# The delta rule's `co`, `ce`, `s16c` and what follows, 1.2 units later in the timetable

## Chip, cores, metric

The kernel runs on the 8 cores of one Trainium2 chip, one prompt sequence and 16 sample sequences per core. The metric is the device time in microseconds of the slowest core, as the median of several executions.

## What is computed

One layer of a hybrid decoder: an RG-LRU branch and a gated delta rule branch on the same normalised input, merged and projected. The change lies in the delta rule. Per head, with a state `S` of 128 x 128, the prompt of 2048 tokens is worked in chunks:

```python
for _ in range((C - 1).bit_length()):
    Tinv = Tinv + jnp.einsum('nbhij,nbhjk->nbhik', Tinv, P)
    P = jnp.einsum('nbhij,nbhjk->nbhik', P, P)
u = jnp.einsum('nbhij,nbhjv->nbhiv', Tinv, vc * bc[..., None])
w = jnp.einsum('nbhij,nbhjk->nbhik', Tinv, kb * jnp.exp(gc)[..., None])
...
def step(S, xs):
    q_i, k_i, u_i, w_i, a_i, gl_i = xs
    v_new = u_i - jnp.einsum('bhck,bhkv->bhcv', w_i, S)
    o_i = jnp.einsum('bhck,bhkv->bhcv', q_i, S) + jnp.einsum('bhij,bhjv->bhiv', a_i, v_new)
    S = S * jnp.exp(gl_i)[..., None, None] + jnp.einsum('bhck,bhcv->bhkv', k_i, v_new)
    return S, o_i
```

After it the output is scaled by its root mean square, by a gain and by a gate.

## The kernel before, in words

Three stages follow each other: normalisation and gate rows (to about 120 us), the delta rule (to about 970 us), then RG-LRU and the output projections. The delta-rule stage runs over 20 segments `k`: four head pairs times five token segments, four of 512 prompt tokens and a short one of 128 sample tokens (`k % 5 == 4`). A full segment has two units `x` of two chunks of 128 tokens each (`cc`), for both heads.

Three strands of work run at the same time, a few segments apart:

- **Input work** of segment k: projections `proj` (PE, L1009), copies `zcd` (VectorE, L1198) and `zca` (ScalarE, L1330), convolutions `conv` (PE, L1024), `silu` (ScalarE, L1349), squares `sqr` (GpSimd, L926), sums `ssum`, decays `dec` with `dexp` and `rs` (ScalarE, exponentials and logarithms).
- **The ladder**, which inverts the triangular matrix: `tr`, `gram` with `qa` (VectorE, L1210 and L1213), `pt`, `d1`, then levels 2 to 7 of `lz` (PE, L1091 and L1095), `ly` (VectorE, L1234), `lb` (ScalarE, L1380, or `lbd` on VectorE), `lx` (PE, L1103), `lxe` (ScalarE, L1385, or `lxed` on VectorE, L1228), and at the end `uw`, `ub`, `wc`. One slot of the ladder is 2.4 units; the second unit stands 1.2 units after the first.
- **The chain** over chunks: `cs` multiplies by the state (PE, L1126 and L1129); `cv` makes the new values `vn` (VectorE, L1249); `qc` copies the query part (ScalarE, L1419); `co` has the products that need the new values, state update and output (PE, L1137 and L1139); `ce` adds them to the float state and makes the output (VectorE, L1260 and L1268); `s16c` copies the state to bfloat16 for the next `cs` (GpSimd, L975). After the second chunk of a unit the output is normalised: `os` (ScalarE, squares, L1407), `orr` (VectorE, L1276), `ors` (ScalarE, logarithm and exponential, L1413 and L1415), `on` (VectorE, L1284), `ont` (PE, L1147), `go` (VectorE, L1293).

The order is set by a timetable in `gdn_order`: each task is put at a time in abstract units, all tasks are sorted by it, and each of the five engines walks the same sorted list and issues its own tasks. The times wait for nothing; they only fix the order in each engine's queue. What is really waited for are semaphores, which name the producing task. A queue runs in its order, so a task whose input is late holds up everything behind it. Chunks of the chain stand 9 units apart. `next_burst` moves the normalisation to the next group of exponentials of the input work, so that ScalarE changes its function table less often; `post` puts its tasks.

PSUM banks 0 and 1 go in turn to `proj`, `conv`, `ssum`, `dec` and `ont`, each of which waits until the reader of the task two before has finished. Banks 2 to 5 are the ladder's, 6 and 7 the chain's. `freed(u)` is the `co` of a unit's second chunk: it releases one of four buffers of `kdec` and `aqk`, or one of three of `wT` and `ub`, to a later unit.

Of the kernel before, what the change touches and what calls it, by code (L numbers as in the profile page):

```python
# [52 lines left out]
def levels(k):  # L53

    return 7 if k % 5 < 4 else 3


def gdn_order():

    when = []

    def put(t, *task):
        when.append((t, len(when), task))
    starts, burst = [], []
    tp = tc = th = 0.0
    ends = [(0.0, 0.0)] * 3
    for k in range(20):
        full = k % 5 < 4  # L70
        half = (0, 1) if full else (0,)
        tp = max(tp, ends[-3][1] - 4.0)
        f = 1.0 if full else 0.55
        burst.append(tp + (28.2 if full else 16.2))
        tc = max(tc, tp + 36.0 * f, ends[-2][1] - (8.0 if k % 5 != 1 else 1.0))
        th = max(th, tc + 1.2 * (len(half) - 1) + 2.4 * (2 * levels(k) + 1 if full else 7))
        starts.append((tp, tc, th))
        tp += 36.0 * f
        tc = starts[-1][1] + 1.2 * (len(half) - 1) + 2.4 * (2 * levels(k) + 1 if full else 7)
        th += 36.0  # L80
        ends.append((tc, th))

    def next_burst(t):

        return min([b for b in burst if t < b < t + 14.0] + [t + 14.0]) if t < burst[-1] else t

    def busy(t):

        return any(b - 1.4 <= t <= b + 3.2 for b in burst)

    def post(t, last, k, x):

        put(t, "ors", k, x)
        t = max(t + 2.2, last + 0.6)
        put(t, "on", k, x)
        put(t + 1.8, "ont", k, x)
        put(t + 2.4, "go", k, x)
        return t + 1.8

    for t, task in ((-0.9, "zs"), (-0.8, "beta"), (-0.2, "soft"), (0.4, "g"), (4.9, "cum"), (5.2, "gexp"), (5.4, "split")):  # L100
        put(t, task, 0)
    for i in range(6):
        put(9.3 + 0.8 * i, "rtr", 0, i)
        put(9.4 + 0.8 * i, "rcp", 0, i)
    for b in range(5):
        put(16.0 + 2.1 * b, "stt", 0, b)
        put(16.6 + 2.1 * b, "stc", 0, b)
    last = 0.0
    for k in range(20):
        s = k % 5  # L110
        full = s < 4
        f = 1.0 if full else 0.55
        tp, tc, th = starts[k]
        half = (0, 1) if full else (0,)

        gap, late = (4.3, 2.1) if full else (2.4, 1.2)
        for n, (hh, j) in enumerate(((0, 1), (1, 1), (0, 0), (1, 0), (0, 2), (1, 2))):
            t = tp + gap * n
            put(t, "proj", k, hh, j)
            put(t - 0.6, "zin", k, hh, j)  # L120
            put(t + 1.9 * f, "zcd" if j == 0 else "zca", k, hh, j)
            if s < 3:
                put(t + 2.6, "hs", k, hh, j)
            t += gap + (late if n < 5 else 0.0)
            put(t, "conv", k, hh, j)
            t += 1.2 if full else 0.6
            put(t, "silu", k, hh, j)
            if j < 2:
                put(t + 0.7, "sqr", k, hh, j)
        for hh in range(2):  # L130
            t = tp + (30.0 + 3.4 * hh if full else 17.4 + 1.2 * hh)
            put(t, "proj", k, hh, 3)
            put(t + (2.0 if full else 1.2), "silu", k, hh, 3)

        if s == 4:
            for n, (hh, j) in enumerate(((0, 1), (1, 1), (0, 0), (1, 0), (0, 2), (1, 2), (0, 3), (1, 3))):
                put(tp + (2.4 * n + 2.0 if j < 3 else 19.5 + hh), "wld", k // 5 + 1, hh, j)
                if j < 3 and k < 19:
                    put(tp + 2.4 * n + 4.6, "dcv", k // 5 + 1, hh, j)

        t = tp + (24.9 if full else 13.7)
        put(tp, "rows", k)
        put(t, "ssum", k)
        put(t + 0.8, "ssc", k)
        t = tp + (26.8 if full else 15.4)
        for x in half:
            put(t + 0.8 * x, "dec", k, x)
            put(t + 1.4 + 1.4 * x, "dexp", k, x)
            put(t + 4.0 + 2.6 * x, "lms", k, x)
        put(t + 2.1, "rs", k)  # L150
        put(t + 3.2, "lam", k)

        e = 2.4
        for x in half:
            t = tc + 1.2 * x
            put(t, "tr", k, x)
            put(t + 0.5, "ktc", k, x)
            put(t + 0.5, "vrc", k, x)
            put(t + 1.2, "kgd", k, x)
            put(t + e, "gram", k, x)  # L160
            put(t + e + 0.6, "qa", k, x)
            put(t + e + 1.5, "y0", k, x)
            put(t + 2 * e, "pt", k, x)
            put(t + 2 * e + 0.5, "ptc", k, x)
            put(t + 3 * e, "d1", k, x)
            put(t + 3 * e + 0.5, "d1e", k, x)
            t += 4 * e
            for lv in range(2, levels(k) + 1):
                put(t, "lz", k, x, lv)
                put(t + 0.5, "ly", k, x, lv)  # L170
                if lv < levels(k):
                    put(t + 0.6, "lbd" if busy(t) else "lb", k, x, lv)
                t += e
                if lv < levels(k) - 1:
                    put(t, "lx", k, x, lv)
                    put(t + 0.5, "lxed" if busy(t) else "lxe", k, x, lv)
                    t += e
            put(t, "uw", k, x)
            put(t + 0.5, "ub", k, x)
            put(t + 0.6, "wc", k, x)  # L180

        if full:
            for c in range(4):
                t = th + 9.0 * c
                x, cc = c // 2, c % 2
                if (s, c) == (0, 0):
                    put(t - 0.5, "s00", k)
                put(t, "cs", k, x, cc)
                put(t + 0.5, "cv", k, x, cc)
                put(t + 0.6, "qc", k, x, cc)  # L190
                put(t + 1.4, "co", k, x, cc)
                put(t + 1.9, "ce", k, x, cc)
                put(t + 2.7, "s16c", k, x, cc)
                if cc == 1:
                    put(t + 3.4, "os", k, x)
                    put(t + 6.0, "orr", k, x)
                    last = post(next_burst(t + 6.5) + 0.7, last, k, x)
        else:
            for hh in range(2):
                t = th + (20.0 if k < 19 else 12.0) * hh  # L200
                put(tc if hh == 0 else t - 7.0, "sq", k, hh)
                put(t, "s1", k, hh)
                put(t + 1.6, "s1c", k, hh)
                put(t + 2.2, "s2", k, hh)
                put(t + 2.8, "sv", k, hh)
                put(t + 3.3, "sc", k, hh)
                put(t + 3.4, "s3", k, hh)
                put(t + 3.9, "so", k, hh)
                for q4 in range(4):
                    put(t + 2.5 + 2.0 * q4, "km", k, hh, q4)  # L210
                    put(t + 4.6 + 2.0 * q4, "s4", k, hh, q4)
                    put(t + 5.2 + 2.0 * q4, "s5", k, hh, q4)
            t = th + (20.0 if k < 19 else 12.0) + 4.5
            put(t, "os", k, 0)
            put(t + 2.5, "orr", k, 0)
            last = post(next_burst(t + 3.0) + 0.7, last, k, 0)
    return [task for t, i, task in sorted(when)]
# [42 lines left out]
class K:  # L260
# [386 lines left out]
    def phase_gdn(self, ph, first):  # L647
        nc, sb, sig = self.nc, self.sb, self.sig
        order = gdn_order()
        V = self.vecs  # L650

# [1279 lines left out]
```

How the kernel before makes its waits and increments, by code:

```python
    def wait_ge(self, sig, value):  # L47
        if value > self.seen.get(sig, 0):
            self.e.wait_ge(sig.sem, sig.base + value)
            self.seen[sig] = value
# [378 lines left out]
        def sp(e, q):  # L429
            for i in range(NT):
                q.wait_ge(x16s, i - NB + 1)
                xin[i % NB].up(e.dma_start(out=xt[i % NB][:], in_=self.xsrc(i)), 16)
                if i == 0:
                    vecs_in.up(e.dma_start(out=self.vecs[:], in_=self.vecs_d), 16)
                elif i == 3:
                    loaded.up(e.dma_start(out=alog[:], in_=self.alog_d.broadcast_to([128, 8])), 16)
                    loaded.up(e.dma_start(out=self.dtb[:], in_=self.dtb_d.broadcast_to([128, 8])), 16)
            q.wait_ge(x16s, NT - 2)
            st_in.up(e.dma_start(out=st_c[:, D:D + 3072], in_=self.sgc), 16)
            st_in.up(e.dma_start(out=st_c[:, 0:D], in_=self.slc), 16)
            st_in.up(e.dma_start(out=st_h[:], in_=self.slh), 16)
            for a in range(2):
                q.wait_ge(rcp, 3 * a + 3)
                row_out.up(e.dma_start(out=self.grow_d[a], in_=gst[a][:]), 16)
            q.wait_ge(row_out, 32)
# [3 lines left out]
            def tri(t, sels):  # L449
                made.up(e.memset(t[:], 1.0))
                for pat, op, base, cm in sels:
                    q.wait_ge(made, made.n)
                    made.up(e.affine_select(out=t[:], in_=t[:], pattern=pat, compare_op=op, fill=0.0, base=base,
                                            channel_multiplier=cm))
```

## Time and profile before

| | us |
|---|---|
| median of 3 runs | 1510.27 (1509.12 to 1511.39) |
| the profiled execution | 1514.58 |
| its span, slowest core (core 2) | 1513.0 |
| spans of the cores | 1498.2 to 1513.0 |
| PE busy / VectorE / ScalarE / GpSimd | 1245.1 / 806.5 / 794.9 / 587.4 |

How it is read: the page gives busy time by engine and in 40 slices of the span. The view of waits adds up, by line, how long an engine stood idle ahead of an instruction and whose result ended that. The timeline gives the instructions of a stretch in order; the bracket at the end of a row is the idle time ahead of it on its engine and what ended it.

### The profile page before, as it was taken

The numbers are of one execution on the slowest core, as the hardware profiler recorded it, in microseconds if no ns is written. First come the engines' busy times: TensorE is split into PE (matmuls) and PEld (weight loads), VectorE is DVE, ScalarE is ACT, GpSimd is POOL, SyncE is SP. The second block draws the span as 40 slices with busy tenths as digits, with TensorE's granted clock in tenths as the row PEclk, the third lists the DMA queues.
The fourth block names the chain that finished last, engine by engine and source line by source line (L and its number), as shares of the span: only waits on it lengthen the run. The fifth ranks groups of instructions, "written<-read, shape, count | busy, mean of one in ns | idle before, by whom it ended". The sixth has DMA issues, their size and how long they took to land. (4 is left out here: it accounts for less than half of the span.)

```text
span 1513.0 us, 29897 instructions; the slowest of 8 cores (1498.2 to 1513.0 us)
## 1 busy us (share of the span) xinstructions
PE 1245.1 (82%) x8988; PEld 773.2 (51%) x9102; DVE 806.5 (53%) x1584; ACT 794.9 (53%) x1770; POOL 587.4 (39%) x884
## 2 busy tenths in 40 slices
PE   4799777788877798877888875697887799999996
PEld 3456565565555565554565564443343344544443
DVE  6436666346667356666456576357677631212235
ACT  6456656456657456656356563186776711111156
POOL 4244462435462434462444351223323322322146
PEclk9999998889999889989889986599998899999998
DMA  7500021011022020031020041101001123331077
GB/s 214 116 2 3 2 42 46 5 57 30 2 38 49 6 71 17 1 46 42 12 79 2 2 85 30 59 15 29 15 15 29 25 46 57 58 54 29 1 227 270
DMA packets 46886, 72.81 MB, mean 48 GB/s; under 512 B 3924, under 2 KB 25660, under 8 KB 46556
## 3 DMA queue, kind: packets, MB, share of 16 engines
q0 software_dynamic: 12096, 23.63, 10.3%
q1 hardware_dynamic: 34636, 47.26, 10.2%
q8 instruction: 80, 1.31, 0.4%
q14 instruction: 74, 0.61, 0.1%
HBM read 75.35 MB, written 19.15 MB: 62 GB/s over the span
## 5 line engine op out<-in xcount | busy, mean ns | idle before, releaser
L1009 PE MATMUL ps<-s_xn,s_w 128*128 128x512 bf16 (+1 forms) x1212 | 264.7, 361 | 42.5 <-ACT s_gzb L1330 10.1
L1009 PEld LDWEIGHTS ps<-s_xn,s_w 128*128 128x128 bf16 x1280 | 114.6, 102 | 145.6 <-issue 60.9
L1234 DVE TENSOR_TENSOR s_gpy<-ps,s_gpy 128x512 bf16<-128x512 f32 (+1 forms) x200 | 134.1, 677 | 97.4 <-PE ps L1091 96.0
L1024 PE MATMUL ps<-s_gzb,s_gdg 128*128 128x512 f32 (+1 forms) x480 | 137.5, 412 | 8.7 <-ACT s_gkq L1349 2.8
L1568 PE MATMUL ps<-s_xn,s_w 128*128 128x512 bf16 (+1 forms) x624 | 138.2, 368 | 5.4 <-PEq L848 4.5
L1855 DVE SCALAR_TENSOR_TENSOR s_mt<-s_ms,ps 128x512 f32<-128x512 f32 (+1 forms) x80 | 48.3, 608 | 173.4 <-PE ps L1792 173.3
L1830 ACT ACTIVATE s_ms<-ps 128x512 f32<-128x512 f32 (+1 forms) x80 | 42.2, 534 | 187.1 <-PE ps L1792 173.5
L1792 PE MATMUL ps<-s_xn,s_w 128*128 128x512 bf16 (+1 forms) x626 | 124.0, 350 | 0.7
L1091 PE MATMUL ps<-s_gpy,s_gpt 128*128 128x128 bf16 x784 | 82.9, 232 | 34.8 <-ACT s_gpy L1385 20.6
L926 POOL TENSOR_TENSOR s_gsq<-s_gkq 128x512 bf16<-128x512 bf16 (+1 forms) x80 | 73.0, 913 | 99.1 <-ACT s_gkq L1349 99.0
L1737 POOL TENSOR_TENSOR s_merged<-s_mt 128x512 bf16<-128x512 f32 (+1 forms) x40 | 44.1, 1104 | 173.1 <-DVE s_mt L1855 172.5
L1380 ACT CAST s_gpt<-ps 128x512 bf16<-128x512 f32 x132 | 76.6, 583 | 53.5 <-PE ps L1095 52.3
L1568 PEld LDWEIGHTS ps<-s_xn,s_w 128*128 128x128 bf16 x640 | 58.3, 103 | 74.9 <-issue 28.7
L1024 PEld LDWEIGHTS ps<-s_gzb,s_gdg 128*128 128x128 f32 x480 | 84.4, 206 | 21.9 <-issue 11.7
L1792 PEld LDWEIGHTS ps<-s_xn,s_w 128*128 128x128 bf16 x640 | 58.1, 99 | 61.9 <-issue 2.6
L1091 PEld LDWEIGHTS ps<-s_gpy,s_gpt 128*128 128x128 bf16 x784 | 54.8, 104 | 57.3 <-issue 49.0
L1385 ACT CAST s_gpy<-ps 128x512 bf16<-128x512 f32 x103 | 59.6, 588 | 38.5 <-PE ps L1103 38.2
L1546 POOL TENSOR_TENSOR s_lm<-s_la 128x1024 f32<-128x1024 f32 (+1 forms) x16 | 32.0, 1999 | 114.3 <-ACT s_la L1619 60.1
L1095 PE MATMUL ps<-s_gpt,s_gpy 128*128 128x128 bf16 x648 | 69.6, 235 | 0.0
L1249 DVE SCALAR_TENSOR_TENSOR s_gvn<-ps,s_gnl,s_gub 128x128 bf16<-128x128 f32 x128 | 38.8, 345 | 51.2 <-PE ps L1126 51.1
L975 POOL CAST s_s<-s_s 128x256 bf16<-128x256 f32 x64 | 25.9, 405 | 102.8 <-DVE s_s L1260 102.5
L1580 PE MATMUL ps<-s_lzb,s_ldg 128*128 128x512 f32 (+1 forms) x160 | 46.7, 416 | 22.6 <-DVE s_lxf L1633 22.6
(272 smaller groups left out, 2849.4 us busy)
## 6 DMA issues: line engine op xcount, KB each, us to landing
s_w<-winr POOLq DMA_DIRECT2D x64, 256.0 KB, 5.1
s_xt<-xp SPq DMA_DIRECT2D x16, 512.0 KB, 5.5
s_xn<-xp SPq DMA_DIRECT2D x16, 512.0 KB, 6.7
yp<-s_xn SPq DMA_DIRECT2D x16, 512.0 KB, 4.4
o_sgs<-s_s SPq DMA_DIRECT2D x28, 256.0 KB, 2.2
s_w<-wbl POOLq DMA_DIRECT2D x8, 256.0 KB, 7.4
s_w<-wbg POOLq DMA_DIRECT2D x8, 256.0 KB, 8.1
s_wout<-wout POOLq DMA_DIRECT2D x1, 2048.0 KB, 15.7
```

Of the source, the lines that this page charges most:

```text
L926: S[nm].up(e.tensor_tensor(out=v3(sqb[hh][j][:, 0:ntok(k)]), in0=c, in1=c, op=ALU.mult))
L1009: i = e.matmul(self.bank(b, 0, c1 - c0), lhsT=W[hh][j][:, kk, :], rhs=self.xn[:, kk, c0:c1], start=(kk == 0), stop=(kk == KC - 1))
L1024: i = e.matmul(dst, lhsT=dg[hh][j][:, i4, :], rhs=src, start=(i4 == 0), stop=(i4 == 3))
L1091: i = e.matmul(self.bank(half(x, 0), b * 128, b * 128 + 128), lhsT=pt[x][rd][:, b, :], rhs=py[x][rd][:, b, 1, :], start=True, stop=True)
L1095: i = e.matmul(self.bank(half(x, 1), b * 128, b * 128 + 128), lhsT=py[x][rd][:, b, 0, :], rhs=pt[x][rd][:, b, :], start=True, stop=True)
L1234: S[nm].up(e.tensor_tensor(out=py[x][lv % 2][:, 0:n, 1, :], in0=v3(self.bank(half(x, 0), 0, n * 128)), in1=py[x][(lv - 1) % 2][:, 0:n, 1, ...
L1380: S[nm].up(e.copy(out=pt[x][lv % 2][:, 0:n, :], in_=v3(self.bank(half(x, 1), 0, n * 128))))
L1385: S[nm].up(e.copy(out=py[x][lv % 2][:, 0:n, 0, :], in_=v3(self.bank(half(x, 0), 0, n * 128))))
L1568: ins = e.matmul(self.bank(b, 0, c1 - c0), lhsT=W[0][j][:, k, :], rhs=self.xn[:, k, c0:c1], start=(k == 0), stop=(k == KC - 1))
L1580: ins = e.matmul(dst, lhsT=dg[g % 2][:, t, :], rhs=src, start=(t == 0), stop=(t == 3))
L1792: i = e.matmul(self.bank(2 * j + u % 2, 0, c1 - c0), lhsT=t[:, k, :], rhs=src[j][:, k, c0:c1], start=(k == 0), stop=(k == KC - 1))
L1855: v_t.up(e.scalar_tensor_tensor(out=o[u % 2][:, 0:w], in0=t[u % 2][:, 0:w], scalar=1.0, in1=self.bank(4 + 2 * j + u % 2, 0, w), op0=ALU.ad ...
```

## The change

In the chain of a full segment, `co`, `ce`, `s16c` and `os` stand 1.2 units later relative to their `cs`, `orr` 0.9 and the base time of the rest of the normalisation 0.7 units later. `cs`, `cv` and `qc` keep their times, as do the short segments. No instruction, buffer or semaphore wait is added or taken away.

```diff
@@ -188,13 +188,13 @@
                 put(t, "cs", k, x, cc)
                 put(t + 0.5, "cv", k, x, cc)
                 put(t + 0.6, "qc", k, x, cc)
-                put(t + 1.4, "co", k, x, cc)
-                put(t + 1.9, "ce", k, x, cc)
-                put(t + 2.7, "s16c", k, x, cc)
+                put(t + 2.6, "co", k, x, cc)
+                put(t + 3.1, "ce", k, x, cc)
+                put(t + 3.9, "s16c", k, x, cc)
                 if cc == 1:
-                    put(t + 3.4, "os", k, x)
-                    put(t + 6.0, "orr", k, x)
-                    last = post(next_burst(t + 6.5) + 0.7, last, k, x)
+                    put(t + 4.6, "os", k, x)
+                    put(t + 6.9, "orr", k, x)
+                    last = post(next_burst(t + 7.2) + 0.7, last, k, x)
         else:
             for hh in range(2):
                 t = th + (20.0 if k < 19 else 12.0) * hh
```

## Rows read from the trace of the kernel before

**Rows 1.** The page: PE's busy time, and the granted clock in 40 slices.

```profile
PE 1245.1 (82%) x8988; PEld 773.2 (51%) x9102; DVE 806.5 (53%) x1584; ACT 794.9 (53%) x1770; POOL 587.4 (39%) x884
PEclk9999998889999889989889986599998899999998
```

**Rows 2.** PE's waits, 120 to 945 us (total, times, longest), and the `co` line.

```profile
PE ps L1091 <- ACT s_gpy L1385: 20.6, 12, 4.0
PE ps L1137 <- DVE s_gvn L1249: 20.4, 24, 2.3
...
PE ps L1103 <- DVE s_gpy L1234: 8.6, 10, 1.5
...
PE ps L1091 <- DVE s_gpy L1234: 5.7, 8, 1.1
...
PE ps L1126 <- POOL s_s L975: 1.3, 1, 1.3
...
L1137 PE MATMUL ps<-s_gvn,s_gkd x128: 216/219/314, 124.7 to 938.0; 128*128 128x128 bf16 x128
```

**Rows 3.** Timeline near 402 us (start, duration, engine, line): `cv`, `co`.

```profile
402.16 0.60 DVE L1249 SCALAR_TENSOR_TENSOR s_gvn<-ps,s_gnl,s_gub 128x128 bf16<-128x128 f32 x2
...
402.91 0.27 PE L1137 MATMUL ps<-s_gvn,s_gkd 128*128 128x128 bf16 x2 [0.41 <-DVE s_gvn L1249]
```

**Rows 4.** Timeline near 383 us: `on`, SiLU, `co`, projection; and `co` at 874.80 us.

```profile
382.33 0.68 DVE L1284 TENSOR_TENSOR s_gon<-s_got,s_gss 128x512 bf16<-128x512 f32 x1
...
383.67 0.60 ACT L1349 ACTIVATE s_gdn_out<-ps 128x512 bf16<-128x512 f32 x1
383.68 0.27 PE L1137 MATMUL ps<-s_gvn,s_gkd 128*128 128x128 bf16 x2 [1.40 <-DVE s_gvn L1249]
...
384.66 1.67 PE L1009 MATMUL ps<-s_xn,s_w 128*128 128x512 bf16 x7
...
874.80 0.27 PE L1137 MATMUL ps<-s_gvn,s_gkd 128*128 128x128 bf16 x2 [1.62 <-DVE s_gvn L1249]
```

**Rows 5.** Timeline: ladder waits for `ly` at 240, near 465 and at 917 us.

```profile
240.38 0.38 PE L1103 MATMUL ps<-s_gpy,s_gpt 128*128 128x128 bf16 x4 [1.46 <-DVE s_gpy L1234]
...
464.69 0.61 DVE L1260 SCALAR_TENSOR_TENSOR s_s<-s_s,s_eglb,ps 128x128 f32<-128x128 f32 x2 [0.18 <-PE ps L1139]
...
465.72 0.69 DVE L1234 TENSOR_TENSOR s_gpy<-ps,s_gpy 128x512 bf16<-128x512 f32 x1
...
466.56 0.38 PE L1103 MATMUL ps<-s_gpy,s_gpt 128*128 128x128 bf16 x4 [1.44 <-DVE s_gpy L1234]
...
917.16 0.38 PE L1091 MATMUL ps<-s_gpy,s_gpt 128*128 128x128 bf16 x4 [1.12 <-DVE s_gpy L1234]
```

**Rows 6.** Timeline, 404 to 415 us: ScalarE's table loads and SiLU, PE behind them.

```profile
404.44 1.28 ACT L1413 ACT_TABLE_LOAD   x1
...
406.26 1.28 ACT L1349 ACT_TABLE_LOAD   x1
...
407.55 0.60 ACT L1349 ACTIVATE s_gkq<-ps 128x512 bf16<-128x512 f32 x1
...
409.93 0.59 PE L1091 MATMUL ps<-s_gpy,s_gpt 128*128 128x128 bf16 x4 [3.00 <-ACT s_gpy L1385]
...
414.95 2.40 PE L1009 MATMUL ps<-s_xn,s_w 128*128 128x512 bf16 x8 [0.47 <-ACT s_gkq L1349]
```

**Rows 7.** Windows: length, busy PE, PEld, DVE, ACT, POOL, granted clock, DMA share, GB/s.

```profile
410.00:412.00 2.00, 2.00 (x11) 1.81 (x12) 0.76 (x2) 1.41 (x4) 0.00 (x0) 0.50 0.00 0
```

**Rows 8.** Timeline at 268 us: a projection that waits for SiLU.

```profile
268.47 1.89 PE L1009 MATMUL ps<-s_xn,s_w 128*128 128x512 bf16 x8 [0.56 <-ACT s_gkq L1349]
```

**Rows 9.** Timeline near 934 us: `on` ahead of `cv`, and `co`.

```profile
933.03 0.69 DVE L1284 TENSOR_TENSOR s_gon<-s_got,s_gss 128x512 bf16<-128x512 f32 x1 [0.77 <-ACT s_gss L1415]
...
934.39 0.37 PE L1137 MATMUL ps<-s_gvn,s_gkd 128*128 128x128 bf16 x2 [2.16 <-DVE s_gvn L1249]
```

**Rows 10.** Timeline at 826 us: `on` beside a GpSimd multiply.

```profile
825.70 1.58 DVE L1284 TENSOR_TENSOR s_gon<-s_got,s_gss 128x512 bf16<-128x512 f32 x1
```

## The prediction

> **What bounds the kernel now.** I read the page first: TensorE (PE) busy 82%, the other engines at most 53%, and a granted clock that dips in the left half of the slices [rows 1]. The slices count both clock levels as busy, so a busy PE is partly a slow PE. The change touches only the delta-rule stage, about 120 to 970 us, so I read next who made PE wait there [rows 2]. None is large against the stage: it is an interlock of four in-order queues, and PE loses time where an operation stands in its queue before its input is there. Two waits lead: a ladder product on ScalarE's copy (20.6 us, 12 times), and L1137, the `co` product, on the `cv` result (20.4 us, 24 times). The second is what the change addresses. The reader should see that `co` comes 64 times, and waits visibly in 24.
>
> I then put the sorted task list beside the timeline. The first and last `co` stand at 74.6 and 761.0 in timetable units and start at 124.7 and 938.0 us [rows 2], so one unit is about 1.18 us and the shift of 1.2 units about 1.4 us.
>
> **What the change does to the queues.** No instruction is added or removed, no semaphore wait is new, no DMA moves except the four state stores, which wait for the moved `ce` and whose end nobody is near. Only orders change. Sorting the list with the new times: on PE 55 of 64 `co` move, in 34 of them past a projection or convolution, in most past a ladder product. On VectorE 50 of 64 `ce` fall behind a `ly`, `qa` or `ssc`. On ScalarE `os` falls behind a ladder copy, SiLU or other work in 27 of 36 cases and `ors` in 18 of 36. On GpSimd 22 of 64 `s16c` fall behind `zin`, `sqr` or `y0`. The next `cs` stands 9 units after the last one, the bfloat copy 3.9 instead of 2.7, so some 5 units (6 us) remain. The one wait of `cs` on that copy (1.3 us) is in the drained end of the stage [rows 2]. The ring buffers that `co` frees are asked for at least 6.6 units later. So the recurrence itself has cover; it would cost its full 1.4 us per chunk if those 5 units were not there.
>
> **A. Plain `co` stalls.** At 402 us: `cv` starts at 402.16, takes 0.60, and `co` starts at 402.91 after 0.41 idle [rows 3]. The other unit's `lz` stands right behind it and has its inputs; in the new order it runs in that gap. Of the 20.4 us, 9.9 us belong to six chunks under B and 2.8 us to the two last chunks under F. The remaining 16 stalls hold 7.7 us. Three are of 1.0 to 1.7 us. I take three quarters, since some work pulled forward meets its next wait: 5.8 us; bounds 2 and 7.7.
>
> **B. Six stalls with `ont` behind `co`** (first 1.40, fifth of the kind 1.62 us) [rows 4]. Here `on` stands ahead of `cv` on VectorE and is done at 383.0. The new order is `ont`, `lz`, projection, `co`. The projection shares its bank with one that SiLU reads from 383.67 for 0.60, so it starts at about 384.3 instead of 384.66: 0.4 us back out of 1.40. The one at 828 us is longer and gives 1.1; three of the second kind I take at 0.2. Sum 2.5 us; bounds 1 and 6.
>
> **C. Ladder behind `ce`.** The four operations of `ce` (two from 464.69, then two more) stand ahead of `ly`, which starts at 465.72; the following `lx` waits 1.44 us [rows 5]. In the new order this `ly` is ahead of `ce`, and `lx` can follow about 1.4 us earlier; the next level gains 1.2. Seven such waits, 1.04 to 1.46 us each (first at 240.38, last at 917.16), hold 8.6 us of the 14.3 us of the two rows that name this releaser [rows 2, 5]. Here no projections fill PE, so the gain survives: four fifths, 6.9 us; bounds 3 and 10.
>
> **D. Table loads of ScalarE, in three places.** At 404.44 the queue is load, two `ors` operations, load, SiLU, `os`, then the ladder's `lxe`; PE stands for 3.00 us until it, and the granted clock is 0.50 (the 1.2 GHz level) in 410 to 412 us [rows 6, 7]. In the new order SiLU and `lxe` are ahead of `ors` and `os`. Worked forward: conv done 404.5, SiLU to 405.1, `lxe` to 405.9, so `lz` need not wait. But the second load then stands ahead of the next SiLU (about 412.7, SiLU to 413.3), and the projection that needs its bank starts at about 413.35 instead of 414.95 [rows 6]. So 1.6 us remain of 3.0, and about 0.5 us because it then runs at the upper clock: 2.1 us each, 6.3 us; bounds 0 and 12.
>
> **E. Pairs of loads that only change places with a SiLU**, six places. Three are even by the same working. In the three of the kind at 262 us SiLU comes first and idles some 0.35 us for its convolution; the projection that is released at 268.47 us would start 0.35 us later [rows 8]. Loss 1.0 us; bounds a gain of 3 and a loss of 5. Over the whole list the switches between table sets go from 76 to 74.
>
> **F. The drained end.** At 933 us `on` sits ahead of `cv` on VectorE and waits 0.77 us, then takes 0.69; `co` stalls 2.16 us [rows 9]. In the new list `cv` is first. Gain 1.4 us; bounds 0 and 2.
>
> **G. `co` behind a projection or convolution.** In 34 chunks the shifted product can now be stuck behind an operation that waits for its bank, with `ce` at the head of VectorE's queue. The trace of before has no such case. Lower bound: a gain of 0.1 us each, since PE work is pulled forward. Upper bound: one full `ce` (1.2 us, four operations) returned to the ladder each, 41 us. I take 0.1 us loss each, 3.4 us, close to the lower end, since what follows `ce` there is mostly work that needs a later PE product anyway.
>
> Sum: 5.8 + 2.5 + 6.9 + 6.3 - 1.0 + 1.4 - 3.4 = 18.5 us. The profiled execution took 1514.6 us (span 1513.0 and 1.6 around it) and would take 1496.1. It is 4.3 us above the median of the runs, so the median goes to about 1491.8; I say 1492, 1.2% faster. What follows the stage starts earlier by the same amount.
>
> **Rivals.**
> 1. *Joined queues* (same or a little faster): what PE gains is waited for at the next operation, as in D where 3.0 became 1.6. If only a quarter of the gains survives, 21.9 us become 5.5, less the 3.4 of G: 2 us, so 1508. For it: ScalarE is fully busy through 404 to 409 us. Against: the seven waits of C are not covered by other work. Chance 0.07.
> 2. *Blocked `ce`* (slower): G at its place, the VectorE queue from `ce` on. It decides from 0.64 us per chunk on (the 18.5 + 3.4 = 21.9 us of the other parts over 34 chunks). At 1.0 us each: 34 - 21.9 = 12 us slower, 1522. For it: VectorE would now wait with `zcd` and `ly` behind it. Against: those need products that stand behind `co` on PE as well. Chance 0.08.
> 3. *Collision of `on` with GpSimd*: 21 of 36 `on` operations move by 0.7 unit. Beside a GpSimd multiply one took 1.58 us instead of the usual 0.69 [rows 9, 10]. If all 21 did so, 0.89 x 21 = 18.7 us of VectorE time would eat the gain: 1510. Chance 0.04, for only a few moved ones meet GpSimd's long multiplies. The Trainium skill ("SBUF — State Buffer", section "SBUF: two separate sides") says that a VectorE operation with two SBUF inputs and a reading GpSimd operation lock each other out of a shared port for a whole instruction. By that rule the collision is real and its number depends on the new alignment; the trace agrees in this one instance.
> 4. *More than summed* (faster): each closed gap also ends a stretch at the 1.2 GHz level, as at 410 us, and D and C reach their upper bounds: 12 + 10 + 7.7 + 6 = 36 us less 3.4, 1478. Chance 0.14.
>
> My forecast case has 0.67. It spans 1483 to 1502. The range of 8 in 10 reaches on to half of rival 4 and to rival 1: 1479 to 1508. A measurement of this kernel can tell about 0.2% (3 us) from no change. Faster by more than that: 0.67 + 0.14 + about 0.03 of rival 1 = 0.84; within: 0.07; slower: 0.09, rival 2 and a part of rival 3.
>
> **What would show it.** A: PE's wait of L1137 for L1249 falls from 20.4 to under 8 us. B: `ont` waits instead, about 1 us a time. C: PE's waits for L1234 behind `co` fall by 6 us or more. D: the 3.0 us waits on the ScalarE copy near 409.9, 631.9 and 856.7 us are gone and the clock stays up after them. E: SiLU's waits near 268 us keep their size. F: no 2 us stall of `co` near the end. G: VectorE's idle time ahead of `ce` (L1260) grows, by less than the ladder loses. The forecast is wrong if the stage does not end 15 to 20 us earlier, or if PE's waits reappear at projections and `ly`.

## The result, and the profile after

The changed kernel takes 1489.19 us in the median, the kernel before 1510.68 us on the same chip. The ratio is 0.9864, with a 95% interval of 0.9848 to 0.9879: 1.4% faster, some 21 us. The forecast was 1492 us. The profiled execution took 1490.32 us (1514.58 before). Executions in which the cores of one die ran at a visibly lower granted clock are left out of every median and ratio in this document.

The page after, with the lines that answer to [rows 1]: the span, busy times, and the granted clock in 40 slices.

```profile
span 1488.7 us, 30009 instructions; the slowest of 8 cores (1478.2 to 1488.7 us)
PE 1243.7 (84%) x9102; PEld 761.3 (51%) x9102; DVE 807.3 (54%) x1584; ACT 788.5 (53%) x1768; POOL 585.6 (39%) x884
PEclk9999999789999999999899985699998999999998
```

The span is 24.3 us shorter than 1513.0. The busy times are almost the same, so the same work stands closer together. The clock line has fewer slices below 9 in its left half than in [rows 1]. The stage's windows (on each kernel cut at the same chunks, ends at 970 and 946 us) give PE idle 170.8 us before and 152.3 after, so 18.5 of the gain are idle time that went. PE busy fell from 679.2 to 673.7 us. The split is rough: in this stretch the trace of before has 1092 records of projection products (L1009), that of after 1151, and time without its record counts as idle, so (an estimate from the gaps around them) some 5 us of the 18.5 belong to the second number. All eight cores together are a better measure, since there about as many records are missing on both sides (5869 and 5873 PE records in the mean). From 120 us to 30 us behind the last state copy, the mean core takes 842.8 us before and 821.1 after; PE idle is 167.3 and 151.0, PE busy 675.4 and 670.1, at a mean granted clock of 0.897 and 0.908. So of 21.7 us, 16.3 are idle time, and 5.3 are the same products run with more of the time at the upper clock level.

Who makes PE wait, after, over the whole span (total us, times, longest). First the lines that answer to [rows 2], then four that the change made large or left.

```profile
PE ps L1091 <- ACT s_gpy L1385: 13.1, 18, 2.1
...
PE ps L1091 <- DVE s_gpy L1234: 5.2, 8, 1.1
PE ps L1103 <- DVE s_gpy L1234: 2.7, 9, 0.9
...
PE ps L1137 <- DVE s_gvn L1249: 1.9, 3, 0.8
...
PE ps L1126 <- POOL s_s L975: 0.8, 1, 0.8
```

```profile
DVE s_s L1260 <- PE ps L1139: 27.4, 21, 4.0
...
PE ps L1009 <- ACT s_gkq L1349: 17.4, 9, 2.3
...
ACT s_gjk L1407 <- DVE s_got L1268: 13.5, 14, 2.2
...
PE ps L1147 <- DVE s_gon L1284: 10.0, 10, 1.9
```

The same view of the kernel before has these values for them:

```profile
DVE s_s L1260 <- PE ps L1139: 28.6, 38, 2.9
...
ACT s_gjk L1407 <- DVE s_got L1268: 10.0, 12, 2.2
...
PE ps L1009 <- ACT s_gkq L1349: 3.9, 7, 0.9
...
PE ps L1147 <- DVE s_gon L1284: 1.9, 3, 0.9
```

The `co` stall (L1137) is all but gone: 20.4 to 1.9 us. The two L1234 lines fell from 14.3 to 7.9 us, the ladder's wait for the ScalarE copy from 20.6 to 13.1. Against that, `ont` (L1147) now waits for `on` ten times, 8.1 us more in all, and a projection waits for a SiLU nine times, 17.4 us instead of 3.9. These six lines add up to 18.5 + 6.4 + 7.5 - 8.1 - 13.5 = 10.8 us; the other 7.7 of the 18.5 us lie in many small lines, the missing records among them.

How early the recurrence is shows where the time came from. The GpSimd copy of the state (L975) starts 3.3 us earlier in the first chunk of k = 5 (350.38 us), 10.3 at k = 10 (565.41), 15.5 at k = 15 (781.59), 20.1 at (17, 1, 1) (895.89) and 23.6 at the last chunk. That is 1.2 us per k on average, spread over the whole stage (3.3, 7.0 and 5.2 us in the first three stretches of five k), and 3.5 us in the drained end.

### The profile page after: what moved, and what is told of

It is laid out like the page before. It is cut to its first block and busy times, and to the rows that moved or that the text cites. A ratio compares the mean times of both kernels' runs of the same rounds, so it can differ in the third digit from the quotient of the medians.

```text
span 1488.7 us, 30009 instructions; the slowest of 8 cores (1478.2 to 1488.7 us)
## 1 busy us (share of the span) xinstructions
PE 1243.7 (84%) x9102; PEld 761.3 (51%) x9102; DVE 807.3 (54%) x1584; ACT 788.5 (53%) x1768; POOL 585.6 (39%) x884
## 3 DMA queue, kind: packets, MB, share of 16 engines
q1 hardware_dynamic: 34636, 47.26, 10.3%
## 5 line engine op out<-in xcount | busy, mean ns | idle before, releaser
L1009 PE MATMUL ps<-s_xn,s_w 128*128 128x512 bf16 (+1 forms) x1280 | 283.6, 368 | 43.6 <-ACT s_gkq L1349 17.4
L1009 PEld LDWEIGHTS ps<-s_xn,s_w 128*128 128x128 bf16 x1280 | 115.1, 103 | 155.6 <-issue 72.4
L1234 DVE TENSOR_TENSOR s_gpy<-ps,s_gpy 128x512 bf16<-128x512 f32 (+1 forms) x200 | 132.7, 676 | 77.5 <-PE ps L1091 76.6
L1568 PE MATMUL ps<-s_xn,s_w 128*128 128x512 bf16 (+1 forms) x640 | 140.2, 368 | 3.9 <-PEq L848 3.9
L1024 PE MATMUL ps<-s_gzb,s_gdg 128*128 128x512 f32 (+1 forms) x480 | 134.4, 405 | 7.7 <-DVE s_gzb L1198 4.5
L1792 PE MATMUL ps<-s_xn,s_w 128*128 128x512 bf16 (+1 forms) x640 | 125.1, 349 | 0.0
L1091 PE MATMUL ps<-s_gpy,s_gpt 128*128 128x128 bf16 x784 | 79.1, 225 | 24.6 <-ACT s_gpy L1385 13.1
L1091 PEld LDWEIGHTS ps<-s_gpy,s_gpt 128*128 128x128 bf16 x784 | 51.7, 100 | 46.4 <-issue 37.2
L975 POOL CAST s_s<-s_s 128x256 bf16<-128x256 f32 x64 | 25.4, 396 | 115.9 <-DVE s_s L1260 115.9
L1095 PE MATMUL ps<-s_gpt,s_gpy 128*128 128x128 bf16 x648 | 66.1, 226 | 0.0
```

Source lines behind the costliest of these rows:

```text
L1009: i = e.matmul(self.bank(b, 0, c1 - c0), lhsT=W[hh][j][:, kk, :], rhs=self.xn[:, kk, c0:c1], start=(kk == 0), stop=(kk == KC - 1))
L1024: i = e.matmul(dst, lhsT=dg[hh][j][:, i4, :], rhs=src, start=(i4 == 0), stop=(i4 == 3))
L1091: i = e.matmul(self.bank(half(x, 0), b * 128, b * 128 + 128), lhsT=pt[x][rd][:, b, :], rhs=py[x][rd][:, b, 1, :], start=True, stop=True)
L1095: i = e.matmul(self.bank(half(x, 1), b * 128, b * 128 + 128), lhsT=py[x][rd][:, b, 0, :], rhs=pt[x][rd][:, b, :], start=True, stop=True)
L1234: S[nm].up(e.tensor_tensor(out=py[x][lv % 2][:, 0:n, 1, :], in0=v3(self.bank(half(x, 0), 0, n * 128)), in1=py[x][(lv - 1) % 2][:, 0:n, 1, ...
L1568: ins = e.matmul(self.bank(b, 0, c1 - c0), lhsT=W[0][j][:, k, :], rhs=self.xn[:, k, c0:c1], start=(k == 0), stop=(k == KC - 1))
```

## The experiments

Each kernel is the kernel before with the edit shown, unless said otherwise. The waits quoted are those of the whole span. Ratios are to the kernel before on the same chip, with 95% intervals.

### One part alone

**Only `co` later.**

```diff
-                put(t + 1.4, "co", k, x, cc)
+                put(t + 2.6, "co", k, x, cc)
```

> Only co moves (1.4 to 2.6), so only TensorE's order changes; ce, s16c, os and the rest keep their places. My terms: A and B (stalls of co at cv) come back, 5.8 + 2.5 = 8.3 us, less G (co behind a projection or convolution while ce still heads VectorE's queue), 3.4 us and more, since here ly also stays behind the late ce: 3 to 8 us faster. Rival, the gain is of the clock and of PE's own order: more than 15 us faster from this alone. Rival, blocked ce: slower than before, because ce stands on VectorE while its co is now behind a ladder product or a projection.

Measured: 1560.24 us against 1508.88, ratio 1.0347 (1.0326 to 1.0368). The waits, in the same form as above:

```profile
DVE s_s L1260 <- PE ps L1139: 90.0, 59, 4.4
ACT s_gjk L1407 <- DVE s_got L1268: 37.2, 23, 2.8
...
PE ps L1091 <- DVE s_gpy L1234: 18.4, 14, 1.9
PE ps L1103 <- DVE s_gpy L1234: 17.9, 19, 2.6
...
PE ps L1137 <- DVE s_gvn L1249: 1.1, 2, 0.6
```

The `co` stall went as in the whole change, and the kernel became 52 us slower. `ce` kept its place and now waits at the head of VectorE's queue for the late product (28.6 to 90.0 us). The ladder's additions stand behind it (14.3 to 36.3 us of PE's time). This is rival 2's mechanism, at 0.8 us per chunk (52/64). The forecast of 3 to 8 us faster missed: it took `co` to be movable without its reader.

**Only `ce` later.**

```diff
-                put(t + 1.9, "ce", k, x, cc)
+                put(t + 3.1, "ce", k, x, cc)
```

> Only ce moves (1.9 to 3.1), so only VectorE's order changes. My term C: ly runs ahead of ce, 6.9 us; PE's stalls of co at cv stay near 20 us. Expected 5 to 8 us faster. Rival, the two moves need each other: with co in its old place the ladder product of the other unit is late anyway and this gives under 2 us.

Measured: 1531.03 us, ratio 1.0154 (1.0134 to 1.0174).

```profile
ACT s_gjk L1407 <- DVE s_got L1268: 33.4, 19, 4.2
...
PE ps L1137 <- DVE s_gvn L1249: 21.2, 25, 2.3
...
DVE s_s L1260 <- PE ps L1139: 9.8, 5, 2.9
```

VectorE waits less for the product, but `os` on ScalarE has kept its place and now waits for `ce` (10.0 to 33.4 us). The blocked head has moved one queue on. `s16c` kept its place too, and GpSimd waits 136.8 us for `ce` instead of 102.5, but `cs` waits for that copy only 2.5 us in all, and the next run, which moves `s16c` along, still loses.

**The chain without what follows it:** `co`, `ce` and `s16c` later.

```diff
-                put(t + 1.4, "co", k, x, cc)
-                put(t + 1.9, "ce", k, x, cc)
-                put(t + 2.7, "s16c", k, x, cc)
+                put(t + 2.6, "co", k, x, cc)
+                put(t + 3.1, "ce", k, x, cc)
+                put(t + 3.9, "s16c", k, x, cc)
```

> co, ce and s16c move, the normalisation (os, orr, ors, on, ont, go) keeps its places. My terms A + B + C - G = 5.8 + 2.5 + 6.9 - 3.4 = 11.8 us faster; PE's wait of co at cv falls to a few us. Rival, all of the gain is here: 20 us or more. If the parts add up, this is e1 and e2 together.

Measured: 1526.01 us, ratio 1.0113 (1.0083 to 1.0143). `os` waits:

```profile
ACT s_gjk L1407 <- DVE s_got L1268: 41.1, 22, 4.2
```

Its timeline (start, duration, engine, line, idle before) has one of these waits, of 2.80 us:

```profile
390.25 0.60 DVE L1268 SCALAR_TENSOR_TENSOR s_got<-s_gqs,s_egc,ps 128x128 f32<-128x128 f32 x2
...
391.00 0.31 ACT L1407 ACTIVATE s_gjk<-s_got 128x128 bf16<-128x128 f32 x1 [2.80 <-DVE s_got L1268]
...
392.19 0.57 ACT L1349 ACTIVATE s_gdn_out<-ps 128x512 bf16<-128x512 f32 x1
...
393.59 0.27 PE L1126 MATMUL ps<-s_s,s_gwT 128*128 128x128 bf16 x2 [0.78 <-ACT s_gwT L1393]
```

ScalarE stands idle for 2.8 us, and a SiLU and the copy that the next chunk's `cs` needs come after it. `cs` then waits too. 11.8 us faster was forecast.

**Only the ScalarE tasks later:** `os`, and `ors` through an argument of its own; `on`, `ont` and `go` stay.

```diff
-    def post(t, last, k, x):
-        put(t, "ors", k, x)
+    def post(t, last, k, x, ors=None):
+        put(t if ors is None else ors, "ors", k, x)
...
-                    put(t + 3.4, "os", k, x)
+                    put(t + 4.6, "os", k, x)
...
-                    last = post(next_burst(t + 6.5) + 0.7, last, k, x)
+                    last = post(next_burst(t + 6.5) + 0.7, last, k, x, next_burst(t + 7.2) + 0.7)
```

> Only ScalarE's tasks os and ors move, everything else keeps its place. My terms D less E: 6.3 - 1.0 = 5.3 us faster, and the 3.0 us stalls of lz on the ScalarE copy near 410, 632 and 857 us are gone. Rival, the table loads only change places: within 2 us of before.

Measured: 1505.35 us, ratio 0.9979 (0.9965 to 0.9992), a gain of 3.2 us where 5.3 were forecast. The 3.0 us stalls of [rows 6] are gone, and a projection waits instead:

```profile
PE ps L1137 <- DVE s_gvn L1249: 20.9, 26, 2.3
...
PE ps L1009 <- ACT s_gkq L1349: 17.3, 9, 2.3
PE ps L1091 <- ACT s_gpy L1385: 12.2, 12, 1.9
```

The three single parts add up to 52.4 + 23.3 - 3.2 = 72.5 us of loss. The whole change gains 20.5 by its ratio. The parts can't be costed apart.

### The whole change less one part

**All but `co`:** `co` stays at 1.4, the rest is later.

```diff
-                put(t + 2.6, "co", k, x, cc)
+                put(t + 1.4, "co", k, x, cc)
```

(This and the next three diffs stand against the changed kernel.)

> The whole change, but co keeps its place (1.4). New theory after the first four runs: the tasks are worth moving only together with everything that waits for them in another queue; what made the single moves slower was a queue whose head waited for the moved task (VectorE at ce 87.8 us instead of 28.6 with co alone, ScalarE at os 33.4 and 41.1 us instead of 10.0 with ce or the chain alone). An early co holds up nobody, so here only the stalls of co at cv (about 20 us of PE) stay: A + B - G is lost, so 5 to 12 us faster than before instead of 21. Rival, co's place carries nearly all: within 4 us of before. Rival, co's place is worth nothing once ce and os have moved: 18 us or more faster.

Measured: 1500.06 us, ratio 0.9945 (0.9927 to 0.9962). The `co` stalls are back (20.3 us, 25 times) and `ce` waits 9.5 us. So the move of `co`, in company, is worth 0.0081, or 12 us, and the other moves without it 8 us.

**All but `os`.**

```diff
-                    put(t + 4.6, "os", k, x)
+                    put(t + 3.4, "os", k, x)
```

> The whole change, but os keeps its place (3.4), 0.3 units behind ce as it stands now (3.1) where it was 1.5 behind. Theory: os at the head of ScalarE's queue waits for ce, near 40 us instead of 13.5, and the ladder copies behind it are late; the gain is gone, 0 to 15 us slower than before, like the chain alone. Rival, os is not what had to move with the chain and it was orr or the rest: 15 us or more faster than before.

Measured: 1522.09 us, ratio 1.0082 (1.0060 to 1.0105).

```profile
ACT s_gjk L1407 <- DVE s_got L1268: 43.0, 27, 4.2
```

Leaving this one task at its place costs 0.0218, or 33 us. It turns a gain of 20.5 into a loss of 12.

**All but `post`:** `ors`, `on`, `ont` and `go` keep their burst. Run twice.

```diff
-                    last = post(next_burst(t + 7.2) + 0.7, last, k, x)
+                    last = post(next_burst(t + 6.5) + 0.7, last, k, x)
```

> The whole change, but ors, on, ont and go keep their times. The new theory: os, which waits for ce at the head of ScalarE's queue, is the task that had to move with the chain; without the later ors the 3 us stalls of lz near 410 us come back (D, three or so places, 2 us each), so 12 to 18 us faster than before. Rival, the table loads of ors are what made the chain alone slow: it stays slower than before.

One execution, 1484.09 us, can be compared; that gives a time and no ratio.

> The same kernel as the one that moves all but ors, on, ont and go, for an interval, since only one undisturbed run of it is there (1484.1 us). In the change the later ors puts its second table load ahead of a SiLU that frees a projection's bank: PE's waits of projections on that SiLU are 17.4 us in nine places, in this kernel 5 us. Theory, the later ors costs: 23 to 27 us faster than before, 2 to 6 us under the change. Rival, the later ors pays (my terms D less E, 5.3 us): 16 us faster.

Measured: 1483.10 us, ratio 0.9831 (0.9812 to 0.9849).

```profile
PE ps L1091 <- ACT s_gpy L1385: 17.1, 14, 2.6
...
PE ps L1009 <- ACT s_gkq L1349: 4.7, 8, 0.9
```

The long projection waits are absent (17.4 to 4.7 us), the ladder's are partly back (13.1 to 17.1), and the kernel is 0.0033, or 5 us, ahead of the change; the two intervals overlap by 0.0001. The later `post` belongs to the change and costs it time.

### The size of the shift

**Half of it** (0.6 units, `s16c` too; 0.45 for `orr`, 0.35 for `post`), against the kernel before:

```diff
-                put(t + 1.4, "co", k, x, cc)
-                put(t + 1.9, "ce", k, x, cc)
+                put(t + 2.0, "co", k, x, cc)
+                put(t + 2.5, "ce", k, x, cc)
...
-                    put(t + 3.4, "os", k, x)
+                    put(t + 4.0, "os", k, x)
```

> All moves halved (co 2.0, ce 2.5, s16c 3.3, os 4.0, orr 6.45, post 6.85). A shift counts only where it passes another task of the same queue: fewer co pass the ladder product behind them, so part of the 20 us of stalls stays. Expected 5 to 15 us faster than before. Rival, the gain hangs on a few orders that come already with half of it: like the change, 18 us or more.

Measured: 1499.70 us, ratio 0.9941 (0.9925 to 0.9957).

**Double** (2.4 units, `s16c` too; 1.8 for `orr`, 1.4 for `post`):

```diff
-                put(t + 1.4, "co", k, x, cc)
-                put(t + 1.9, "ce", k, x, cc)
+                put(t + 3.8, "co", k, x, cc)
+                put(t + 4.3, "ce", k, x, cc)
...
-                    put(t + 3.4, "os", k, x)
+                    put(t + 5.8, "os", k, x)
```

> The same tasks moved twice as far (co 3.8, ce 4.3, s16c 5.1, os 5.8, orr 7.8, post 7.9): one whole ladder slot. The stalls of co at cv are already gone after half a slot (1.9 us left), so nothing more is to be had there; ly of the second ladder slot also runs ahead of ce, but the bfloat state comes 1.4 us nearer to the next cs. Expected: like the change within 5 us, 16 to 24 us faster than before. Rival, the recurrence becomes the bound: slower than the change by 10 us or more, with PE waits of cs on s16c.

Measured: 1496.63 us, ratio 0.9916 (0.9896 to 0.9935).

```profile
DVE s_s L1260 <- PE ps L1139: 48.8, 28, 4.4
...
ACT s_gjk L1407 <- DVE s_got L1268: 22.2, 15, 3.2
...
PE ps L1126 <- POOL s_s L975: 3.0, 2, 2.1
```

Half the shift already removes most `co` stalls (2.4 us left) but keeps more of the L1103 waits (7.1 against 2.7 us), while the ladder's wait for the ScalarE copy is lower (8.9 against 13.1 us). More than half of what it lacks is not waiting at all: the mean core's stage is 10.7 us longer than with the full shift, 4.6 us of it PE idle and 6.1 us PE busy (granted clock 0.896 against 0.908). The double shift makes `ce` and `os` wait again; why was not worked out, and its forecast, 16 to 24 us faster, missed with 13. `cs` waits for its state copy only 3.0 us, so even at this shift the recurrence is not what bounds the stage. Of the three, 1.2 units is the best by the slowest core, which is the metric. Against the double shift that is largely the spread of the cores: in the profiled executions the mean core's stage is only 3.0 us longer with it (824.1 against 821.1 us).

### Term G: `co` behind a projection

**Capped:** the change, and each projection, convolution, `ssum` or `ont` that would stand within 1.2 units ahead of a `co` is put right behind it. It applies to 34 `co`. Against the changed kernel:

```diff
-    return [task for t, i, task in sorted(when)]
+    tasks = sorted(when)
+    for e in [x for x in tasks if x[2][0] == "co"]:
+        passed = [x for x in tasks if e[0] - 1.2 < x[0] <= e[0] and x < e and x[2][0] in ("proj", "conv", "ssum", "ont")]
+        tasks = [x for x in tasks if x not in passed]
+        i = tasks.index(e)
+        tasks[i + 1:i + 1] = passed
+    return [task for t, i, task in tasks]
```

> The whole change, but every projection, convolution, ssum and ont that co would pass is put directly behind it, so co passes ladder products only (34 of 64 co stand earlier than in the change). This measures my term G by itself. If G is my 0.1 us each, 3 us faster than the change (about 24 us faster than before); if the upper end of G held (1.2 us each), far more. Rival: behind a projection co has its cv ready for sure, in front of it co stalls again as before; then this loses 3 to 8 us against the change.

Measured: 1486.11 us, ratio 0.9859 (0.9821 to 0.9897). Beside the change's 0.9864 this tells nothing. The profiled execution does show an effect: the mean core's PE idle is 142.8 us instead of 151.0, but PE busy 673.3 instead of 670.1.

**Capped, and `post` as before.** The edit just shown, on the kernel called "all but `post`" above.

> Both leaves of the change put together: the whole change with ors, on, ont and go at their old times, and projections, convolutions, ssum and ont directly behind the co that would have passed them. If the two add up: about 5 us (the later ors) and 3 us (the passed projections) under the change, 1480 to 1485 us, 26 to 29 us faster than before. Rival, they don't add, because the ladder behind the projection is what fills the wait for the SiLU: like the change, 21 us.

Measured: 1477.15 us, ratio 0.9794 (0.9778 to 0.9810). Line numbers are 6 higher from the edit on, so L1266 is `ce`, L1143 `co`, L1413 `os`, L1015 a projection, L1355 its SiLU.

```profile
DVE s_s L1266 <- PE ps L1145: 12.3, 8, 4.2
...
PE ps L1143 <- DVE s_gvn L1255: 7.2, 9, 2.2
...
ACT s_gjk L1413 <- DVE s_got L1274: 6.6, 7, 2.2
...
PE ps L1015 <- ACT s_gkq L1355: 4.7, 7, 0.9
```

Without the cap `ce` waits 30.5 us and `os` 14.1 (all but `post`); with it 12.3 and 6.6, for 6.1 us more of `co` stalls. The ratio moves from 0.9831 to 0.9794, 5.6 us, and the intervals don't meet. This version beats both kernels, by 2.1% against the one before.

## Why the prediction came out right, and which steps of it did not

**The total.** 18.5 us were forecast. The ratio gives 20.5, the two profiled executions 24.3, of which 4 are the distance of the first from its median (the second is 1 off). The likeliest case held. Two of its premises failed, and the runs show how far the sum was helped by errors of opposite sign. Of the prediction's own signs of being wrong, the stage ended early enough (23.6 us), but PE's waits did reappear at projections (17.4 us, nine times) without eating the gain.

**A, plain `co` stalls: right.** 20.4 to 1.9 us, where under 8 was forecast. I had held back a quarter of it as work that "meets its next wait"; such waits are there, `ont`'s above all. With G's and F's terms, `co`'s move was priced at 5.8 + 2.5 + 1.4 - 3.4 = 6.3 us; in company it measured 12.

**B, `ont`: the sign came as forecast, the size is open.** It waits ten times instead of three, about 1 us each, 10.0 us in all and 8.1 more than before. No run measures the 2.5 us of this term alone.

**C, ladder behind `ce`: right.** The L1234 waits fell by 6.4 us for a forecast of 6 or more. The seven waits of [rows 5] are gone. The timeline of the changed kernel shows the new order: `ly` (L1234) ahead of `ce` (L1260). Four waits of 1.0 to 1.1 us stand elsewhere, the last one below.

```profile
463.08 0.69 DVE L1234 TENSOR_TENSOR s_gpy<-ps,s_gpy 128x512 bf16<-128x512 f32 x1 [0.38 <-PE ps L1091]
463.69 0.60 DVE L1260 SCALAR_TENSOR_TENSOR s_s<-s_s,s_eglb,ps 128x128 f32<-128x128 f32 x2
...
897.02 0.38 PE L1091 MATMUL ps<-s_gpy,s_gpt 128*128 128x128 bf16 x4 [1.11 <-DVE s_gpy L1234]
```

How much of the gain is C's alone no run tells.

**D, table loads in three places: stall right, gain too large.** The timeline of the changed kernel at the place of [rows 6]:

```profile
400.73 1.28 ACT L1413 ACT_TABLE_LOAD   x1
...
404.36 0.38 PE L1091 MATMUL ps<-s_gpy,s_gpt 128*128 128x128 bf16 x4 [0.98 <-ACT s_gpy L1385]
...
405.75 1.28 ACT L1349 ACT_TABLE_LOAD   x1
407.05 0.60 ACT L1349 ACTIVATE s_gkq<-ps 128x512 bf16<-128x512 f32 x1
...
407.79 3.44 PE L1009 MATMUL ps<-s_xn,s_w 128*128 128x512 bf16 x8 [2.28 <-ACT s_gkq L1349]
```

And the window behind that wait, in the columns of [rows 7]:

```profile
408.00:410.00 2.00, 2.00 (x6) 0.73 (x5) 0.00 (x0) 0.12 (x1) 0.83 (x1) 0.50 0.00 0
```

The 3.00 us wait is 0.98 now, and as forecast the second load stands ahead of the next SiLU, with a projection behind that. From one projection to the next it took 9.92 us before (405.03 to 414.95) and 7.95 after (399.84 to 407.79). The record of the first product at 405.03 is missing, 0.2 us, so 2.2 us were gained, where 1.6 was the forecast. But the step went on with "about 0.5 us because it then runs at the upper clock", and that failed. PE stood for 2.28 us ahead of the projection, the granted clock was 0.50, and its eight products took 3.44 us instead of 2.40. From the ladder product behind the first projection to the one behind the second the three places give 10.64, 10.61 and 11.11 us before, 9.49, 9.55 and 10.51 after: 1.15 + 1.06 + 0.60 = 2.8 us, not 6.3. These stretches also hold what the other moves do there. The third place was misread in the prediction: PE stood 4.01 us there, not 3.0, and stands 1.48 now.

The later `ors` was not even what most of D hung on. In the kernel that moves all but `post` the three stalls are 1.63, 1.62 and 2.62 us instead of 3.00, 3.02 and 4.01, with the first at this row:

```profile
400.36 0.38 PE L1091 MATMUL ps<-s_gpy,s_gpt 128*128 128x128 bf16 x4 [1.63 <-ACT s_gpy L1385]
```

So 1.4 us per place go without moving `ors`. Moving it takes another 0.6 to 1.1 off each stall and puts a 2.28 us wait at the projection.

The Trainium skill ("ScalarE: Activation LUTs", section "What ACT_TABLE_LOAD costs") gives about 1283 ns for a load and a further 1380 ns of drain for each switch. Here the load agrees at 1.28 us, while the SiLU follows its start after 1.30 us (405.75 to 407.05), and the copy ahead of the load ends at 405.74; no drain shows. With that drain, by estimate from the page's figure, the 2.28 us wait would have been 3.7.

**E, six pairs that change place with a SiLU: the sum right by chance, both kinds wrong.** I took three at a loss of 0.35 us and three as even. The first kind:

```profile
261.94 1.28 ACT L1349 ACT_TABLE_LOAD   x1
263.23 0.60 ACT L1349 ACTIVATE s_gkq<-ps 128x512 bf16<-128x512 f32 x1
263.97 3.39 PE L1009 MATMUL ps<-s_xn,s_w 128*128 128x512 bf16 x8 [1.85 <-ACT s_gkq L1349]
```

The wait is 1.85 us where [rows 8] has 0.56. From the start of the projection ahead of it to the end of this one, the three places took 7.46, 7.22 and 7.22 us before and 9.54, 8.68 and 7.76 after: a loss of 2.1 + 1.5 + 0.5 = 4.1 us. The three "even" ones wait 1.65 us and still gain, since a ladder stall of 2.3 us went: from one ladder product to another 8.49, 8.53 and 7.35 us before, 7.22, 7.17 and 7.23 after, 2.8 us in sum. E is -1.3 us for a forecast of -1.0. My check "SiLU's waits keep their size" was the wrong one to set; the projection's wait behind it grew. Through the nine places of D and E, PE waits 17.4 us instead of 3.9, and the kernel with all but `post` shows what they cost net of the ladder stalls that went: 5 us. The loads don't vanish when `ors` moves. They stand ahead of another SiLU.

**F, the drained end: right in kind, too small.** The last two `co` of the changed kernel, for the 2.16 us of [rows 9]:

```profile
910.72 0.37 PE L1137 MATMUL ps<-s_gvn,s_gkd 128*128 128x128 bf16 x2 [0.84 <-DVE s_gvn L1249]
...
914.31 0.37 PE L1137 MATMUL ps<-s_gvn,s_gkd 128*128 128x128 bf16 x2 [0.65 <-DVE s_gvn L1249]
```

From chunk (17, 1, 1) to the last it takes 19.99 us instead of 23.49. That is 3.5 us for a forecast of 1.4 and a bound of 2: I had counted one reordering of `on`, not the whole drained chain.

**G, `co` behind a projection: right, a little small.** Removing it in 34 chunks gives 5.6 us more (0.16 us each for my 0.1), seen where `post` stays in its old burst. With the later `post` the same edit shows nothing that the intervals can tell. My sign for it was wrong: `ce`'s idle time did not grow (28.6 to 27.4 us), and it lies in fewer and longer waits (21 for 38, the longest 4.0 for 2.9). That the additions which now stand ahead of it fill that time is argued, not shown.

**The premise that failed: terms that can be added.** Each term was worked out with all queues in their new order, and none said what a term needs from the others. The single parts cost 52 and 23 us, the chain without `os` 17, and the whole without `os` 12. Rival 2, a blocked `ce`, has a price of 52 us when `ce` stays; in the change it isn't there because `ce` moves with `co`, and `os` with `ce`. I had costed `os` only through the table loads beside it, and it is worth 33 us.

**The other rivals.** Rival 1, joined queues, holds locally: at the first place of D a stall of 3.00 us became one of 0.98 and one of 2.28. Rival 3 is absent: `on` takes 700 ns in the mean, 717 before, and the longest is 1.57 us, 1.58 before. Rival 4 did not happen: C and D stayed below their upper bounds, D below its forecast, and only 5.3 of 21.7 us are time at the clock; what gave more than its bound was F.

**Idle time and clock.** The time of the stage in each profiled execution, as the mean of the eight cores, from 120 us to 30 us behind the last state copy (us). PE's products are the same in all of them, so a difference in PE busy is read as time at the lower clock level; the granted clock beside it moves with it in the main.

| kernel | stage | PE idle | PE busy | granted clock |
|---|---|---|---|---|
| before | 842.8 | 167.3 | 675.4 | 0.897 |
| the change | 821.1 | 151.0 | 670.1 | 0.908 |
| only `co` | 888.2 | 198.2 | 689.9 | 0.885 |
| all but `os` | 851.9 | 178.3 | 673.6 | 0.904 |
| half the shift | 831.8 | 155.6 | 676.2 | 0.896 |
| all but `post` | 815.4 | 148.5 | 666.9 | 0.909 |
| capped | 816.1 | 142.8 | 673.3 | 0.904 |
| capped, `post` as before | 808.4 | 144.1 | 664.4 | 0.914 |

The second execution of "all but `post`" has 150.4 and 664.3 us, so differences of 2 to 3 us between two rows can be noise. An `os` left behind costs waits: 27.3 of 30.8 us. The half shift lacks more in clock than in waits (6.1 and 4.6 us). The views of waits, from which most terms of the prediction were taken, do not show that part. The later `post`'s 2.5 and 3.2 us are too near the noise to be told apart.

**Still open.** No run separates what of the 5.3 us of clock follows from the idle time that went. Nor is C isolated from A in the whole change.

## What to carry to other kernels

When a product is moved later to close a stall, move in each queue the first operation that reads its result, and the first that reads that one, by the same amount; in this kernel one left behind blocked its queue's head and cost more than the whole gain (33 us against 20). A fixed cost in a queue, such as a pair of table loads, is not removed by moving it: look up which operation stands behind it in the new order and who waits for that. After a change that pays, try its parts "all but one": here one of them (`post`) cost 5 us, and undoing it with a cap on what the moved product may stand behind took the gain from 1.4% to 2.1%.

## What the runs showed of the hardware that was not expected

The same eight products of a projection took 1.89 us (317.46 us) behind a wait of 1.65 us, 2.84 to 3.57 us behind waits of 1.85 to 2.28 us in five places, and 1.89 us behind a wait of 1.85 in one more (699.77 us). The first stretch had a granted clock of 1.00, that of 3.39 us had 0.50. So after a wait of some 2 us the products behind it took 0.95 to 1.7 us longer in five places of six. What sets the sixth apart is open. First the stretch with 3.39 us, then the one behind the 1.65 us wait:

```profile
264.50:266.50 2.00, 2.00 (x6) 0.73 (x5) 0.00 (x0) 0.00 (x0) 0.51 (x1) 0.50 0.00 0
```

```profile
317.50:319.30 1.80, 1.80 (x11) 0.85 (x12) 0.00 (x0) 0.29 (x1) 1.00 (x1) 1.00 0.74 264
```
